# A fourth buffer of weight halves in the dense layers of a two-layer hybrid trunk

**Profiler page.** One profiled execution on the slowest core, in us unless ns is written; L12 is line 12 of the kernel. 1 busy time (PEld: TensorE's weight loads), 2 busy tenths in 40 slices (PEclk: granted clock), 3 DMA queues, 4 the chain that ended last, 5 costly groups with the idle time before them and its releaser, 6 DMA issues.

```text
span 1631.2 us, 24804 instructions
## 1 busy us (share of the span) xinstructions
PE 1572.2 (96%) x9127; PEld 1255.6 (77%) x9127; DVE 1298.9 (80%) x1568; ACT 1102.5 (68%) x1305; POOL 92.9 (6%) x69
## 2 busy tenths in 40 slices
PE   7989999998998989999999999999999999999997
PEld 7768999998998979666776676776776776776775
DVE  4666655555787774998998998999998998999996
ACT  5566444444654364777877877877878778778785
POOL 0001100000002310200000000000000000000000
PEclk9999999999999999999999999999999999999999
DMA  8323555454442228899999999999999999999980
GB/s 306 132 103 109 182 181 204 159 206 155 152 171 104 103 101 332 300 378 386 359 382 370 370 382 360 376 380 363 375 381 360 376 380 355 382 380 353 384 328 11
DMA packets 188259, 455.72 MB, mean 279 GB/s; under 512 B 4088, under 2 KB 4586, under 8 KB 188186
## 3 DMA queue, kind: packets, MB, share of 16 engines
q1 hardware_dynamic: 184938, 443.82, 74.4%
q0 software_dynamic: 2928, 10.17, 2.4%
q10 hardware_dynamic: 320, 0.73, 0.1%
HBM read 449.45 MB, written 5.26 MB: 279 GB/s over the span
## 4 chain that ended last, share of the span: by engine, by line
issue 56%; PE 30%; DVE 7%; ACT 4%; POOL 2%; DMA 0%; POOLq 0%; ACTq 0%; DVEq 0%
PE bank L694 30%; DVE split_mem L1582 1%; DVE mem L1723 1%; DVE split_mem L2060 1%; ACT mem L1217 1%; ACT split_mem L1167 1%; POOL out L660 1%; POOL mem L668 1%; DVE mem L1625 1%; DVE split_mem L1587 0%; DMA rows<-norm_mix 0%; DVE mem L1794 0%; DVE mem L1542 0%; DVE mem L1757 0%; POOL mem L635 0%
## 5 line engine op out<-in xcount | busy, mean ns | idle before, releaser
L694 PE MATMUL bank<-split_mem 128*128 128x256 f32 (+1 forms) x8064 | 1463.8, 342 | 22.8 <-DVE split_mem L1582 8.5
L694 PEld LDWEIGHTS bank<-split_mem 128*128 128x128 f32 (+1 forms) x8064 | 1143.4, 178 | 308.8 <-issue 16.2
L2060 DVE TENSOR_TENSOR split_mem<-mem,split_mem 128x1024 fp32r<-128x1024 f32 x668 | 811.8, 1229 | 80.0 <-ACT split_mem L1475 75.2
L1475 ACT CAST split_mem<-mem 128x1024 fp32r<-128x1024 f32 x672 | 705.8, 1052 | 200.8 <-PE bank L694 200.1
L1582 DVE TENSOR_TENSOR split_mem<-mem,split_mem 128x1024 fp32r<-128x1024 f32 x172 | 215.2, 1261 | 170.9 <-ACT split_mem L1167 170.8
L1167 ACT CAST split_mem<-mem 128x1024 fp32r<-128x1024 f32 x172 | 178.0, 1044 | 182.8 <-PE bank L694 182.7
L694 PE MATMUL bank<-mem 128*64 128x128 f32 (+7 forms) x376 | 42.2, 317 | 4.5 <-POOL mem L635 3.9
L660 POOL DMA_INDIRECT out<-mem,flag x8 | 11.6, 1452 | 533.4 <-ACT mem L1462 533.4
L1491 ACT ACTIVATE mem<-bank,small 96x512 f32<-96x512 f32 x56 | 38.4, 685 | 3.9 <-DVE small L2005 3.9
L694 PEld LDWEIGHTS bank<-mem 128*64 128x64 f32 (+2 forms) x376 | 34.0, 173 | 8.8 <-issue 6.2
L2067 DVE TENSOR_TENSOR mem<-mem,bank 96x512 f32<-96x512 f32 x56 | 37.9, 677 | 0.0
(11 more groups left out here) (195 smaller groups left out, 513.4 us busy)
## 6 DMA issues: line engine op xcount, KB each, us to landing
mem<-moe_w_gate SPq DMA_DIRECT2D x56, 2048.0 KB, 9.2
mem<-moe_w_up SPq DMA_DIRECT2D x56, 2048.0 KB, 9.2
mem<-moe_w_down SPq DMA_DIRECT2D x56, 2048.0 KB, 9.3
mem<-ssd_w_in SPq DMA_DIRECT2D x10, 2048.0 KB, 8.0
mem<-ffn_w_gate SPq DMA_DIRECT2D x7, 2048.0 KB, 8.0
mem<-ffn_w_up SPq DMA_DIRECT2D x7, 2048.0 KB, 8.1
mem<-ffn_w_down SPq DMA_DIRECT2D x7, 2048.0 KB, 7.9
mem<-attn_w_in SPq DMA_DIRECT2D x5, 2048.0 KB, 11.8
```

Of the source, the lines that this page charges most:

```text
L694: return nc.tensor.matmul(o, lhsT, rhs, start=start, stop=stop, skip_group_check=shared)
L1475: nc.scalar.copy(wsplit[:, EXPERT_BUFFER[n % EXPERT_SPLITS], 0, :].rearrange("p (k n) -> p k n", n=w.shape[2]), quarter(w, q)).then_inc(w_ ...
L2060: tt_(lo, quarter(w, q), hi.bitcast(F32), ALU.subtract).then_inc(w_lo, 1)
```

**Old kernel.**

| | us |
|---|---|
| time, median of 3 runs (lowest to highest) | 1633.66 (1632.45 to 1633.93) |
| profiled execution: own time | 1633.12 |
| profiled execution: span | 1631.2 |
| TensorE busy with products | 1572.2 (96%) |
| DVE busy | 1298.9 (80%) |
| ACT busy | 1102.5 (68%) |
| POOL busy | 92.9 (6%) |

**Computes.**

```python
for i in range(DEPTH):                       # DEPTH = 2
    h = rms_norm(x, norm_mix[i])
    if i % 2 == 0:
        x = x + diff_attention(h, ...)
        h = rms_norm(x, norm_ffn[i])
        x = x + (silu(h @ w_gate) * (h @ w_up)) @ w_down
    else:
        x = x + ssd_mixer(h, ...)            # in-projection, causal conv, chunked scan, gated norm, out-projection
        h = rms_norm(x, norm_ffn[i])
        x = x + moe_swiglu(h, ...)           # top 2 of 8 experts
```

**Change tried.**

`SPLITS` goes from 3 to 4, and the experts use the same four buffers. The squares of x lose their own 2048 columns in `mem`; they, the squares of attention's values, and the gains of the router's norm move into columns that other data does not need at that time. Each split in the dense programs of ACT and DVE stands where the split of the quarter before it stood. In the expert layer the row of gains is loaded later, the rows are scaled in place, and ACT waits for that before it writes the first expert's result.

```diff
@@ -47,8 +47,7 @@
 BUCKETS = 32
 DENSE_RING = 3
 RING = 7
-SPLITS = 3
-EXPERT_SPLITS = 4
+SPLITS = 4
 QUARTER = 1024
 SLOT = 4096
 
@@ -236,7 +235,7 @@
         tables = sb("tables", [P, 768])
 
         split_mem = sb("split_mem", [P, SPLITS * 2 * QUARTER + 3 * 2048], F32R)
-        wsplit = split_mem[:, 0:EXPERT_SPLITS * 2 * QUARTER].rearrange("p (s a b) -> p s a b", s=EXPERT_SPLITS, a=2)
+        wsplit = split_mem[:, 0:SPLITS * 2 * QUARTER].rearrange("p (s a b) -> p s a b", s=SPLITS, a=2)
 
         def act_parts(at, *shape):
             names = " ".join("abcd"[:len(shape)])
@@ -252,10 +251,10 @@
 
 
         HEAD = KD * T
-        SLOT_AT = 4 * HEAD
+        SLOT_AT = 3 * HEAD
         mem = sb("mem", [P, SLOT_AT + RING * SLOT])
         xT = mem[:, 0:HEAD].rearrange("p (k t) -> p k t", k=KD)
-        hT = mem[:, HEAD:2 * HEAD].rearrange("p (k t) -> p k t", k=KD)
+        sqT = mem[:, 4 * HEAD:5 * HEAD].rearrange("p (k t) -> p k t", k=KD)
 
         def slot_mem(s):
             return mem[:, SLOT_AT + s * SLOT:SLOT_AT + (s + 1) * SLOT]
@@ -276,7 +275,7 @@
             assert at <= end, (at, end)
             return got
 
-        LAYER = (mem, 2 * HEAD, SLOT_AT + 3 * SLOT)
+        LAYER = (mem, HEAD, SLOT_AT + 3 * SLOT)
 
         qT, kT, V, oT, bias, A, L, lam_in, st, sqb, rq = carve(
             [(HEADS, T), (HEADS, T), (TT, D), (HEADS, T), (HEADS, T), (2, 384), (2, 2 * 384), (4 * HD,), (2, 16),
@@ -298,9 +297,9 @@
         scratch = nc.dram_tensor("bias_by_distance", (HEADS, 512), F32).ap()
         h_rows = nc.dram_tensor("h_rows", (T, D), F32).ap()
 
-        xnat, hnat = carve([(TT, D), (TT, D)], mem, 2 * HEAD, SLOT_AT)
-        ehid, esg, Pm, ynat, gain_row = carve([(512,), (2, 512), (TT, SLOTS), (D,), (D,)], mem, 0, 2 * HEAD)
-        hrow = hnat[:, 0, :]
+        xnat, hrow, ynat = carve([(TT, D), (D,), (D,)], mem, HEAD, SLOT_AT)
+        gain_row = ynat
+        ehid, esg, Pm = carve([(512,), (2, 512), (TT, SLOTS)], mem, 0, HEAD)
         lg, oh, tw, rj, cj, router = carve(
             [(TT, E), (4, TT * E), (12, TT * E), (TT, JOBS + 1), (TT, JOBS + 2), (KD, E)], tables, 0, 768)
         next_token, this_token = flag[0:SLOTS, 2:3], flag[0:SLOTS, 3:4]
@@ -419,7 +418,7 @@
             FULL_BASE[b] += 1
         WQ = 4 * ND
 
-        EXPERT_BUFFER = [SPLITS] + [(WQ - SPLITS + i) % SPLITS for i in range(SPLITS)]
+        EXPERT_BUFFER = [(WQ + i) % SPLITS for i in range(SPLITS)]
 
         def tile_finished(eng, tile, job):
 
@@ -615,8 +614,6 @@
                     nc.gpsimd.tensor_tensor(z_, z_, rstd[:, 0:T].unsqueeze(1).broadcast_to([P, 2, T]),
                                             ALU.mult).then_inc(z_scaled, 1)
 
-            pool.wait_ge(rstd_ready, 3)
-            pool.dma_start(gain_row[:, :], norm_ffn[1:2, :].broadcast_to([P, D])).then_inc(in_gain_row, 16)
             pool.wait_ge(w0_ready, 1)
             for g in range(GROUPS):
 
@@ -641,14 +638,17 @@
             for i in XNAT_BANK:
                 B.released(pool, ("xnat", i))
             pool.dma_start(out[0].rearrange("(a p) n -> p a n", p=P), xnat[:, :, :]).then_inc(summed, 16)
+            pool.wait_ge(token_rate, 1)
+            pool.dma_start(gain_row, norm_ffn[1:2, :].broadcast_to([P, D])).then_inc(in_gain_row, 16)
             pool.wait_ge(in_gain_row, 16)
+            pool.wait_ge(summed, 16)
             pool.wait_ge(w_used, WQ + 4 * EXPERT["gate", 2])
             for i in XNAT_BANK:
                 at = (slice(None), i // 2, slice((i % 2) * 512, (i % 2 + 1) * 512))
-                nc.gpsimd.tensor_tensor(hnat[at], xnat[at], gain_row[:, (i % 2) * 512:(i % 2 + 1) * 512],
+                nc.gpsimd.tensor_tensor(xnat[at], xnat[at], gain_row[:, (i % 2) * 512:(i % 2 + 1) * 512],
                                         ALU.mult).then_inc(rows_ready, 1)
             pool.wait_ge(rows_ready, 4)
-            pool.dma_start(h_rows.rearrange("(a p) n -> p a n", p=P), hnat[:, :, :]).then_inc(in_h_rows, 16)
+            pool.dma_start(h_rows.rearrange("(a p) n -> p a n", p=P), xnat[:, :, :]).then_inc(in_h_rows, 16)
             pool.wait_ge(in_h_rows, 16)
             pool.wait_ge(summed, 16)
 
...
@@ -1332,9 +1332,10 @@
             raw_hi(0, 0)
             split(0, 0)
             raw_hi(0, 1)
+            split(0, 1)
             for n, (kind, t) in enumerate(DT):
                 before = DT[n - 1]
-                split(n, 1)
+                split(n, 2)
                 attention(4 * n)
                 if n == 0:
                     raw_hi(0, 2)
@@ -1372,7 +1373,7 @@
                         y_hi(g - 1)
                 if before == ("ssd_out", 0):
                     y_hi(GROUPS - 1)
-                split(n, 2)
+                split(n, 3)
                 if n == 0:
                     raw_hi(0, 3)
                     squares(0)
@@ -1385,7 +1386,7 @@
                     raw_hi(2, 3)
                     squares(2)
                 attention(4 * n + 1)
-                split(n, 3)
+                split(n + 1, 0)
                 if n == 0:
                     constant_columns()
                     token_rms(0, T + TT)
@@ -1398,7 +1399,7 @@
                     token_rms(2, T + TT)
                     conv_first_tap(0, (0, 1))
                 attention(4 * n + 2)
-                split(n + 1, 0)
+                split(n + 1, 1)
                 attention(4 * n + 3)
                 if n == 0:
                     act.wait_ge(lam_dot, 2)
@@ -1458,6 +1459,7 @@
 
                 act.wait_ge(w_used, job * 4 * NE + WQ)
                 act.wait_ge(this_ready, job + 1)
+                act.wait_ge(rows_ready, 4)
                 for half in range(2):
                     fn(ynat[0:SLOTS, half * 512:(half + 1) * 512], bank[4 + half][0:SLOTS, :], ACT.Identity,
                        scale=this_weight).then_inc(y_ready_e, 1)
...
@@ -1564,7 +1566,7 @@
             def sum_squares(n):
                 dve.wait_ge(sq_ready, 4 * n + 4)
                 for half in (4, 2, 1):
-                    last = tt_(hT[:, 0:half, :], hT[:, 0:half, :], hT[:, half:2 * half, :], ALU.add)
+                    last = tt_(sqT[:, 0:half, :], sqT[:, 0:half, :], sqT[:, half:2 * half, :], ALU.add)
                     if half > 1:
                         link(last)
                 last.then_inc(sum_ready, 1)
...
```

More of the change, by code:

```diff
@@ L728, in mean_of_sum @@
                 pe.wait_ge(sum_ready, n + 1)
-                mm(bank[b][:, 0:T], C("mean_d"), hT[:, 0, :], True, True)
+                mm(bank[b][:, 0:T], C("mean_d"), sqT[:, 0, :], True, True)
                 for tt in range(TT):
-                    last = mm(bank[b][:, T + tt:T + tt + 1], hT[:, 0, tt * P:(tt + 1) * P], C("mean_d")[:, 0:1],
+                    last = mm(bank[b][:, T + tt:T + tt + 1], sqT[:, 0, tt * P:(tt + 1) * P], C("mean_d")[:, 0:1],
                               True, True)
@@ L831, in attention @@
                     pe.wait_ge(o_sq, b + 1)
-                    B.finish(mm(bank[6][:, :], C("mean_v"), hT[:, 2 * b:2 * b + 2, :], True, True), ("o_ms", b))
+                    B.finish(mm(bank[6][:, :], C("mean_v"), qT[:, 2 * b:2 * b + 2, :], True, True), ("o_ms", b))
             for t in range(6):
@@ L1045, in split_products @@
                         pe.wait_ge(w_lo, job * 4 * NE + (WQ + 4 * m + q + 1))
-                        buf = EXPERT_BUFFER[q % EXPERT_SPLITS]
+                        buf = EXPERT_BUFFER[q % SPLITS]
                         for j in range(2):
@@ L1147, in squares @@
                     B.released(act, (SUMMED[n], b))
-                    fn(hT[:, 2 * b:2 * b + 2, :], xT[:, 2 * b:2 * b + 2, :], ACT.Square).then_inc(sq_ready, 1)
+                    fn(sqT[:, 2 * b:2 * b + 2, :], xT[:, 2 * b:2 * b + 2, :], ACT.Square).then_inc(sq_ready, 1)
             def token_rms(n, width):
@@ L1222, in attention @@
                     B.ready(act, ("o", b))
-                    fn(hT[:, 2 * b:2 * b + 2, :], bank[VALUES_BANK[b]][:, :], ACT.Square).then_inc(o_sq, 1)
+                    fn(qT[:, 2 * b:2 * b + 2, :], bank[VALUES_BANK[b]][:, :], ACT.Square).then_inc(o_sq, 1)
                 if at in O_MEAN_AT:
@@ L1226, in attention @@
                     B.ready(act, ("o_ms", b))
-                    B.release(fn(hT[:, 2 * b:2 * b + 2, :], bank[6][:, :], ACT.Ln, bias=C("eps")), ("o_ms", b))
+                    B.release(fn(qT[:, 2 * b:2 * b + 2, :], bank[6][:, :], ACT.Ln, bias=C("eps")), ("o_ms", b))
                     B.released(act, ("o_ms", b))
-                    fn(hT[:, 2 * b:2 * b + 2, :], hT[:, 2 * b:2 * b + 2, :], ACT.Exp, scale=-0.5).then_inc(o_rstd, 1)
+                    fn(qT[:, 2 * b:2 * b + 2, :], qT[:, 2 * b:2 * b + 2, :], ACT.Exp, scale=-0.5).then_inc(o_rstd, 1)
                 if at in O_SCALE_AT:
@@ L1473, in split @@
                         n = 4 * EXPERT[tile] + q
-                        act.wait_ge(w_used, job * 4 * NE + (WQ + n - EXPERT_SPLITS + 1))
```

(7 more changed lines are left out.)

**Estimate beforehand.** The prediction took TensorE to set the pace in the dense layers, so only its waits for weight splits could go: 7.5 us minus 1.5 us gives 6 us. It forecast 1627.5 us, between 1624 and 1632.5 us.

**Effect.** About level: a run takes 0.30% less time than it did.

The changed kernel takes 1630.85 us (median of 17 runs, 1626.76 to 1632.73) against 1634.42 us for the kernel before in the same comparison. The ratio is 0.9970, with a 95% interval of 0.9961 to 0.9978: faster by 0.3%, or 4.9 us. The two medians are only 3.6 us apart because the runs of each kernel fall into a faster and a slower group, some 4 us apart, and before's median lies in the faster one, the changed kernel's in the slower. The profiled execution took 1629.37 us, with a span of 1627.5 us.

The account below looks back on a forecast made before the run.

Parts of the forecast that it names:

- buffer and order cancel in the wait of a split: Dense layers: each ACT and DVE split still starts at the same point of TensorE's progress, with one quarter more lead.
- the waits for the new inputs at the two layer changes stay: At the layer changes, TensorE's waits for residuals and new inputs were to stay.
- about 7.5 of the 8.5 us of split waits: TensorE's six waits for weight splits: a lead of 2.9 us was to cover about 7.5 us of 8.5.
- The 3.2 us at the start: Part of the 8.5 us of split waits, placed at the start, around the token norm.
- the 4.1 us in the convolution: Part of the 8.5 us of split waits, in the convolution stage, 3.4 us the longest; its chain runs through a DVE split.
- 1.5 us would be lost to a longer wait for GpSimd's state inputs: Behind the convolution: TensorE, arriving earlier, waits longer at the 3.9 us wait that hangs on DVE work; 1.5 us off.
- the gain row and the moved squares cost nothing: Expert stage: the gain row, now loaded there, is wanted only an expert later and costs nothing.
- the sum of 6 us: Whole kernel: 7.5 us of split waits gone minus 1.5 us lost gives 6 us, so 1627.5 us.

Follow-up runs that it names:

- order in SSD only: Changed kernel with four buffers, but the old order of splits up to the end of the dense FFN, the new one from SSD's first tile; ratio 0.9960 to before.
- three splits moved: Against the full change with two splits moved back, the split ahead of the SSD token norm also goes behind it and first convolution work; ratio 0.9938 to before.

**Why the prediction was right in the time, and where its sum missed.**

The main cause of the measured 4.9 us is that TensorE waits less, and the fourth buffer is what allows it. In the profiles TensorE's time without products fell from 59.0 to 53.4 us; 3.8 of these 5.6 us are waits for weight splits, which fell from 8.5 to 4.7 us. With the new order of splits but three buffers the kernel took 1677.39 us, 2.6% more than before, and with the moved memory alone it did not change (0.9997).

The order is not needed for the gain. With the fourth buffer and every split in its old place, the kernel was faster by 0.59% (ratio 0.9941, 0.9927 to 0.9955); with buffer and order together, by 0.30% (0.9970, 0.9961 to 0.9978). The buffer alone lets a split start one quarter earlier in TensorE's progress, so ACT's idle time for TensorE ahead of splits falls from 182.7 to 109.5 us, and the residual sums, new inputs and scan inputs queued behind the splits come earlier. The order puts one more split ahead of each of these steps and brings that wait back to 172.3 us; in exchange TensorE gets a reserve of split weights. For TensorE's waits the two uses of the buffer come to the same: 53.9 us without products with the buffer alone, 53.4 us with the order as well. What sets 0.59% apart from 0.30% is, as far as the profiles show it, the time of the products themselves, 1571.4 against 1574.1 us at a mean granted clock of 0.992 against 0.987. What lowers the clock with the order is not shown; the last section has what the traces say of it.

A table of stages, from the starts of the same products in each trace (the mean of the token norm ahead of SSD, the first transpose of the scan's inputs, the gated norm's mean, the end of the span), shows where each part pays, in us:

| stage | before | buffer and order | buffer alone | both, two splits moved |
|---|---|---|---|---|
| attention and FFN | 419.65 | 420.43 | 418.99 | 413.80 |
| convolution | 54.60 | 52.08 | 52.17 | 52.09 |
| scan | 114.27 | 114.02 | 110.98 | 113.88 |
| output projection and experts | 1042.68 | 1040.97 | 1043.16 | 1040.73 |
| whole span | 1631.2 | 1627.5 | 1625.3 | 1620.5 |
| of it TensorE's products | 1572.2 | 1574.1 | 1571.4 | 1569.2 |
| of it without products | 59.0 | 53.4 | 53.9 | 51.3 |

Point by point:

- The prediction held that buffer and order cancel in the wait of a split, and that the waits for the new inputs at the two layer changes stay. Both were right for this change: at the change into SSD, DVE stands 1.53 us for ACT's split before and 1.65 us after, and the new inputs cost 4.7 us before and 4.6 us after. What it did not ask is what the buffer does without the order: these waits then fall to 2.5 us. With the full change and only the two splits ahead of the residual sums put back behind them they cost 2.5 us too, and the kernel was faster by 0.57% (0.9943, 0.9929 to 0.9956).
- That about 7.5 of the 8.5 us of split waits would go was too much: 3.8 us went. Two terms failed. The 3.2 us at the start were put around the token norm, but 2.8 us of them are TensorE's wait for the very first split of the kernel, ahead of which there is nothing to lead; it is 2.8 us in every run. Of the 4.1 us in the convolution only 2.2 us went, because DVE and ACT work off the convolution in one queue with the splits: at 455.34 us DVE splits behind convolution work in the trace after, and TensorE starts at 456.53 us, as in the trace before, with one quarter more behind it.
- That 1.5 us would be lost to a longer wait for GpSimd's state inputs did not come: that wait is 3.9 us before and after. The work that releases it came earlier with TensorE. It falls to 3.1 us with the buffer alone.
- That the gain row and the moved squares cost nothing was right: the run that has only these moves took 0.9997 (0.9986 to 1.0009) of before.
- Waits that the sum left out, in attention and the scan, fell by 1.8 us, and the products took 1.9 us more. Neither was in the sum. The output projection and experts took 1.7 us less: 0.57 us is one of the split waits, and most of the rest is no wait but 16 products of the router, which took 3.24 us before (granted clock 0.58) and 1.94 us after (1.00).

So the sum of 6 us came near the measured 4.9 us in part by luck: a gain put too high by 3.7 us and a loss of 1.5 us that did not happen partly cancelled, and shorter waits outside the sum filled in.

Against the buffer alone, the order costs TensorE 2.1 us of longer waits at the layer changes and 1.7 us in the scan, and gives back as much in the waits for splits (7.4 to 4.7 us) and in attention. The rest of the 3.0 us in the scan is mostly 48 products after the wait for state inputs, 5.82 us against 4.69 us at a granted clock of 0.51 against 0.65. No run moved the scan's splits alone.

The Trainium skill, in the page "Perfetto Trace Analysis", section "Tensor Engine Instruction (MATMUL, LD_WEIGHTS)", says that ACT and DVE are strict FIFO (first in, first out). The traces agree: with the new order and three buffers, the new inputs cost TensorE 10.4 us instead of 4.7 us, since the residual sum stood in DVE's queue behind a split without a buffer.

**What to carry to other kernels.**

A deeper ring can be spent in two ways: let the producers' queues run on (leave the order), or hold a larger reserve for the consumer (move each producer step earlier). Measure both halves apart, since the two gains do not add; here the buffer alone gave 0.59% and both together 0.30%. Then add up TensorE's time with and without products in each profile before a wait is blamed: here the two kernels waited alike (53.9 and 53.4 us) and differed in the time of the products. Where an in-order queue mixes refills with steps that the consumer waits for, look at each such step for a refill ahead of it that cannot start yet, and put that refill behind it: two of them were worth about a quarter of a per cent here, half of it in waits.

**What the runs showed of the hardware.**

The same wait of TensorE can be followed by a fast or a slow stretch. Ahead of the first 120 products of the FFN it waited 2.40 us before and 2.31 us after, and these products took 14.62 us and 16.09 us (TensorE's timelines of before and of after):

```profile
156.29 14.62 PE L694 MATMUL bank<-split_mem 128*128 128x256 f32 x120 [2.40 <-DVE split_mem L1560]
```

```profile
153.46 16.09 PE L694 MATMUL bank<-split_mem 128*128 128x256 f32 x120 [2.31 <-DVE split_mem L1562]
```

The granted clock of these stretches (the last column but two) was 1.00 and 0.90:

```profile
156.00:171.00 15.00, 14.71 (x122) 14.72 (x123) 11.53 (x15) 8.46 (x14) 5.47 (x6) 1.00 0.52 156
```

```profile
153.00:170.00 17.00, 16.54 (x125) 16.52 (x125) 11.89 (x16) 9.14 (x14) 5.08 (x6) 0.90 0.50 136
```

The Trainium skill, in the page "TensorE: Matmul & The Clock Gate", section "What's actually happening", gives two levels, 1.2 and 2.4 GHz, and no level between; a granted share of 0.90 then is a stretch partly at the lower one. The traces agree as far as they go: the 48 products from 506.11 to 511.93 us of the trace after ran at a share of 0.51, those from 200 to 250 us at 1.00. In the traces of before, of the full change, of the moved memory alone and of the order in SSD only, 4 of 7 layer changes with a wait of 2.3 to 2.4 us were followed by the slow form, some 1.5 us longer. After the seven of 1.2 us (buffer alone, two and three splits moved, order in SSD only) none was; after the two of 5.2 us (order with three buffers) both were. Other waits do not part as cleanly. The wait of 2.47 us ahead of the last 96 products of the FFN is the same in all eight traces, and these products took 11.8 us in three of them and 13.2 to 13.3 us in five. The convolution's waits of 1.7 to 1.9 us ahead of 120 products (full change, order in SSD only, two and three splits moved) were all four followed by the slow form, 16.1 to 16.2 us.

Counts like these are no proof, and no run here changes the clock alone. But they would explain why moving two splits saved more in the timed runs, 0.27% or about 4.4 us (0.9970 less 0.9943), than the 2.1 us that the waits show, and why the full change, with the same waits in sum, stays behind the buffer alone. The timed runs fit: the full change had a mean granted clock of 0.986 or 0.987 in ten of 17 runs (1629.4 to 1632.7 us) and of 0.990 to 0.992 in the other seven (1626.8 to 1629.4 us), the buffer alone 0.991 or 0.992 in four of five (1625.1 to 1627.1 us) and 0.988 in one (1627.8 us). It also bears on the two profiled spans, which differ by only 3.7 us: TensorE's time without products fell by 5.6 us, and the slow form followed both layer changes in the profile after, and neither in the one before.
